# Splitting both matrices of the first expert in the router's pauses, in an fp32 encoder layer with 16 experts on one core

### What does this kernel compute?

```python
def group_limited_route(xt, w_router, b_router):
    scores = jax.nn.sigmoid((xt @ w_router).astype(jnp.float32))
    ...
    _, local = lax.top_k(in_group, TOP_K)          # top 2 of 16 experts, inside one group
    ...
def expert_block(args):                            # a block of 128 rows of one expert
    xblk, e = args
    hid = jax.nn.silu(xblk @ w_gate[e]) * (xblk @ w_up[e])     # 1024 -> 512
    return hid @ w_down[e]                                     # 512 -> 1024
...
y = jax.ops.segment_sum(yb * buf_g[:, None], buf_tok, num_segments=t + 1)[:t]
return y.reshape(bsz, seq, d)
```

### What does the change do?

The high parts of gate and up of expert 0 change buffers (gate in `whi[0]`, up in `whi[1]`), ACT does the router's exponential ahead of both, DVE makes the low parts of gate one chunk later in its chain and those of up (`first_lo(1, c)`) after the row indices, still in the router's phase. In the experts' phase DVE starts with the low part of gate of expert 1 instead of up of expert 0, ACT makes its high part ahead of the rows of expert 1, and the order on PE is as it was. The last down product goes to banks 0 and 1, does not wait for the copies of the one before out of banks 6 and 7, and DVE makes its left operand's low part (`dve_hT`) ahead of these copies.

```diff
             def router_act(act):
+                act.wait_ge(lg_psum, 1)
+                nc.scalar.activation(R[:, 0], psum[4][:, 0:NT * NE]..., ACT.Exp, scale=-1.0).then_inc(e_done, 1)
                 for part in range(2):
                     act.wait_ge(first_in[0][part], 16)
                     for c in range(CH):
-                        nc.scalar.activation(chunk(whi[1 - part], c), chunk(w[0][:, part], c), ACT.Copy).then_inc(w0_hi, 1)
-                    if part == 0:
-                        act.wait_ge(lg_psum, 1)
-                        nc.scalar.activation(R[:, 0], psum[4][:, 0:NT * NE]..., ACT.Exp, scale=-1.0).then_inc(e_done, 1)
+                        nc.scalar.activation(chunk(whi[part], c), chunk(w[0][:, part], c), ACT.Copy).then_inc(w0_hi, 1)
...
             def router_dve(dve):
...
-                first_lo(0)
-                first_lo(1)
                 dve.wait_ge(e_done, 1)
...
-                first_lo(2)
+                first_lo(0, 0)
                 dve.wait_ge(rk_psum, 1)
...
                 dve.sem_inc(list_in, 1)
-                first_lo(3)
+                for c in range(1, CH):
+                    first_lo(0, c)
...
                 dve.sem_inc(idx_done, 1)
+                for c in range(CH):
+                    first_lo(1, c)
...
             def pe_down(pe, s, m, u, first, banks=(6, 7)):
...
-                    pe.wait_ge(s["ye"], m * 2 + (h + 1))
+                    if banks[0] == 6:
+                        pe.wait_ge(s["ye"], m * 2 + (h + 1))
...
                 # PE, start of the experts' phase
-                    pe_up(pe, main, 0, 0, 1, CH)
+                    pe_up(pe, main, 0, 0, 1, CH, whi[1])
...
                 # ACT, start of the experts' phase
                     act_gate(act, main, 0, 0)
+                    split_hi(act, main, 0, 1, 0)
                     act_rows(act, main, 1)
-                    split_hi(act, main, 0, 1, 0)
+                    act.wait_ge(main["up_psum"], 1)
...
                 # DVE, the last step, and the start of the phase
                             split_lo(dve, main, 2, u, first)
+                            dve_hT(dve, main, m)
                             dve_out(dve, main, m - 1, i, 1 - u)
-                            dve_hT(dve, main, m)
...
-                            dve_out(dve, main, m, i, u)
+                            dve_out(dve, main, m, i, u, (6, 7) if ahead else (0, 1))
...
-                    dve.sem_inc(main["w_lo"], CH)
-                    split_lo(dve, main, 1, 0, CH)
+                    dve.sem_inc(main["w_lo"], 2 * CH)
+                    split_lo(dve, main, 0, 1, 2 * CH)
                     dve_hidden(dve, main, 0, 0)
                     dve_rows(dve, main, 1)
-                    split_lo(dve, main, 0, 1, 2 * CH)
                     pairs(dve, step)
```

More of the change, by code:

```diff
@@ L2129, in router_pe @@
                         pe.wait_ge(w0_lo, k // 2 + 1)
-                    for p_, (a, b) in enumerate(((xghi, whi[1]), (xghi, wlo[0][:, 0]), (xglo, whi[1]))):
+                    for p_, (a, b) in enumerate(((xghi, whi[0]), (xghi, wlo[0][:, 0]), (xglo, whi[0]))):
                         ins = nc.tensor.matmul(psum[2][:, :], a[:, k, :], b[:, k, :], start=(k + p_ == 0), stop=(k == KT - 1 and p_ == 2))
@@ L2134, in router_act @@
             def router_act(act):
+                act.wait_ge(lg_psum, 1)
+                nc.scalar.activation(R[:, 0], psum[4][:, 0:NT * NE].rearrange("p (n e) -> p n e", n=NT), ACT.Exp, scale=-1.0).then_inc(e_done, 1)
                 for part in range(2):
@@ L2137, in router_act @@
                     for c in range(CH):
-                        nc.scalar.activation(chunk(whi[1 - part], c), chunk(w[0][:, part], c), ACT.Copy).then_inc(w0_hi, 1)
-                    if part == 0:
-                        act.wait_ge(lg_psum, 1)
-                        nc.scalar.activation(R[:, 0], psum[4][:, 0:NT * NE].rearrange("p (n e) -> p n e", n=NT), ACT.Exp, scale=-1.0).then_inc(e_done, 1)
+                        nc.scalar.activation(chunk(whi[part], c), chunk(w[0][:, part], c), ACT.Copy).then_inc(w0_hi, 1)
                 for a in range(2):
@@ L2164, in first_max, with first_lo @@
                     link(V.tensor_tensor(oh, cand, least.unsqueeze(2).to_broadcast([P, NT, n_]), ALU.is_equal))
-                def first_lo(c):
-                    dve.wait_ge(w0_hi, c + 1)
-                    nc.vector.tensor_tensor(chunk(wlo[0][:, 0], c), chunk(w[0][:, 0], c), chunk(whi[1], c).bitcast(f32), ALU.subtract).then_inc(w0_lo, 1)
+                def first_lo(part, c):
+                    dve.wait_ge(w0_hi, part * CH + (c + 1))
+                    nc.vector.tensor_tensor(chunk(wlo[0][:, part], c), chunk(w[0][:, part], c), chunk(whi[part], c).bitcast(f32), ALU.subtract).then_inc(w0_lo, 1)
                 es = cst[:, K_SLOT:K_SLOT + NE]
@@ L2307, in pe_rows, with pe_up @@
                     ins.then_inc(s["xT_psum"], 1)
-            def pe_up(pe, s, m, u, part, first):
+            def pe_up(pe, s, m, u, part, first, high=None):
                 for k in range(KT):
@@ L2315, in pe_up @@
                         pe.wait_ge(s["w_lo"], first + (k // 2 + 1))
-                    hi, lo = whi[(1 - u, u)[part]][:, k, :], wlo[u][:, part, k, :]
+                    hi, lo = (whi[(1 - u, u)[part]] if high is None else high)[:, k, :], wlo[u][:, part, k, :]
                     for p_, (a, b) in enumerate(((xghi, hi), (xghi, lo), (xglo, hi))):
@@ L2325, in pe_hidden, with pe_down @@
                 ins.then_inc(s["hT_psum"], 1)
-            def pe_down(pe, s, m, u, first):
+            def pe_down(pe, s, m, u, first, banks=(6, 7)):
                 pe.wait_ge(s["hT_done"], m + 1)
@@ L2336, in pe_down @@
                         for p_, (a, b) in enumerate(((hhi, hi), (hhi, lo), (hlo, hi))):
-                            ins = nc.tensor.matmul(psum[6 + h][:, :], a[:, f, :], b[:, f, c], start=(f + p_ == 0), stop=(f == 3 and p_ == 2))
+                            ins = nc.tensor.matmul(psum[banks[h]][:, :], a[:, f, :], b[:, f, c], start=(f + p_ == 0), stop=(f == 3 and p_ == 2))
                     ins.then_inc(s["y_psum"], 1)
@@ L2369, in dve_hidden, with dve_out @@
                 dve.wait_ge(s["hid"], m + 1)
-            def dve_out(dve, s, m, q, u):
+            def dve_out(dve, s, m, q, u, banks=(6, 7)):
                 dve.wait_ge(s[f"stored{u}"], (q + 1) * 16)
@@ L2374, in dve_out @@
                     dve.wait_ge(s["y_psum"], m * 2 + (h + 3))
-                    nc.vector.tensor_copy(ye[:, u, h * F:(h + 1) * F], psum[6 + h][:, :]).then_inc(s["ye"], 1)
+                    nc.vector.tensor_copy(ye[:, u, h * F:(h + 1) * F], psum[banks[h]][:, :]).then_inc(s["ye"], 1)
             def dve_free(dve, s):
@@ L2520, in step @@
                             pe_rows(pe, main, m + 2, i + 1, u)
-                        pe_down(pe, main, m, u, first + (CH if ahead else 0))
+                        pe_down(pe, main, m, u, first + (CH if ahead else 0), (6, 7) if ahead else (0, 1))
                     for s in (main, over):
```

### What did one profiled run look like?

The page is one execution under the profiler, slowest core; times in us unless marked ns, Lnnn a source line. Parts: engine busy times, 40 slices in busy tenths (PEclk is TensorE's granted clock), DMA queues, the critical chain, the costliest instruction groups (busy, mean ns, idle before and its releaser), DMA issues. The chain is left out here.

```text
span 1659.6 us, 25807 instructions
## 1 busy us (share of the span) xinstructions
PE 1545.5 (93%) x9770; PEld 1293.6 (78%) x9786; DVE 988.4 (60%) x1456; ACT 702.0 (42%) x1235; POOL 337.5 (20%) x249
## 2 busy tenths in 40 slices
PE   8999999999999999999899999889989699999990
PEld 8999888888877778777688887768868578888870
DVE  5433267776666666653443443543255599999985
ACT  3222233333444544444322232224360267777762
POOL 0333133441444433342000000100001000001005
PEclk8999999999999999999999999999999699999995
DMA  8322221221311111212333334344201899999944
GB/s 267 79 70 73 66 76 51 76 65 30 85 50 41 52 41 50 52 47 57 118 99 90 101 89 142 124 149 126 81 3 35 334 350 398 399 400 399 398 171 165
DMA packets 219730, 228.08 MB, mean 137 GB/s; under 512 B 9600, under 2 KB 165376, under 8 KB 219520
## 3 DMA queue, kind: packets, MB, share of 16 engines
q1 hardware_dynamic: 216336, 214.89, 39.5%
q0 software_dynamic: 3312, 12.06, 2.0%
HBM read 210.68 MB, written 16.25 MB: 137 GB/s over the span
## 5 line engine op out<-in xcount | busy, mean ns | idle before, releaser
L260 PE MATMUL bank<-xres_lo,ring_lo 128*128 128x512 f32 x1088 | 409.6, 413 | 1.8 <-PEq L175 1.8
L260 PEld LDWEIGHTS bank<-xres_lo,ring_lo 128*128 128x128 f32 x1088 | 205.4, 189 | 46.2 <-issue 2.2
L260 PE MATMUL bank<-xT_lo,ring_lo 128*128 128x512 f32 x448 | 176.2, 393 | 0.0
L260 PE MATMUL bank<-m_yhi,ring_lo 128*128 128x512 f32 x384 | 123.4, 395 | 6.1 <-DVE yT_lo L1650 6.1
L241 ACT ACTIVATE ring_lo<-ring 128x1024 fp32r<-128x1024 f32 x80 | 84.3, 1057 | 87.4 <-PE bank L260 85.6
L246 POOL TENSOR_TENSOR ring_lo<-ring,rs_hi 128x1024 fp32r<-128x1024 f32 x32 | 78.8, 2480 | 208.7 <-ACT rs_hi L241 208.7
L275 PE MATMUL bank<-rs_hi,xres_lo 128*128 128x256 f32 x384 | 112.4, 293 | 6.0 <-issue 6.0
L246 POOL TENSOR_TENSOR ring_lo<-ring,ring_lo 128x1024 fp32r<-128x1024 f32 x36 | 85.9, 2385 | 138.1 <-ACT ring_lo L241 138.1
L275 PE MATMUL bank<-ring_lo,xres_lo 128*128 128x256 f32 x384 | 109.7, 286 | 0.0
L275 PE MATMUL bank<-rs_hi,xT_lo 128*128 128x256 f32 x384 | 109.7, 286 | 0.0
L246 DVE TENSOR_TENSOR ring_lo<-ring,ring_lo 128x1024 fp32r<-128x1024 f32 x44 | 53.8, 1226 | 69.6 <-ACT ring_lo L241 69.0
(11 more groups left out here) (471 smaller groups left out, 3708.0 us busy)
## 6 DMA issues: line engine op xcount, KB each, us to landing
ring<-in_mix_w_in SPq DMA_DIRECT2D x104, 512.0 KB, 3.9
yT<-in_moe_w_gate SPq DMA_DIRECT2D x8, 2048.0 KB, 12.9
yT<-in_moe_w_up SPq DMA_DIRECT2D x8, 2048.0 KB, 14.1
w<-in_moe_w_gate SPq DMA_DIRECT2D x8, 2048.0 KB, 14.7
yT<-in_moe_w_down SPq DMA_DIRECT2D x8, 2048.0 KB, 13.0
w<-in_moe_w_up SPq DMA_DIRECT2D x8, 2048.0 KB, 14.5
w<-in_moe_w_down SPq DMA_DIRECT2D x8, 2048.0 KB, 12.7
expert_rows<-e_ye SPq DMA_DIRECT2D x16, 512.0 KB, 10.0
```

The costliest lines, as they stand in the source:

```text
L260: ins = nc.tensor.matmul(bank[:, 0:cols], a, b[:, k, :], start=(k + m == 0), stop=(k == KT - 1 and m == 2))
```

### How fast was the old version?

| what | before |
|---|---|
| median time of three executions | 1661.28 us |
| the profiled execution's own time | 1661.6 us |
| its span in the profile | 1659.6 us |
| PE busy, of the span | 93% |
| experts' phase, PE busy in 1360 to 1608 us | 247.82 of 248 us, granted clock 1.00 |
| the same stretch, DVE busy | 245.78 of 248 us |
| the same stretch, ACT busy | 187.53 of 248 us |
| the same stretch, DMA share of its 16 engines | 0.98, 374 GB/s |
| 1325 to 1342 us, PE busy | 11.23 of 17 us, granted clock 0.90 |
| distance of two 128x512 matmuls at full clock | 0.23 us |
| 1608 to 1660 us, PE busy | 9.46 of 52 us |

### What was expected?

PE has no pause in the experts' loop, so only its waits at the two ends can move. Front 3.0 us and end about 3.1 us sum to 6.1 us, to 1655.2 us; predicted 1655.4 us, range 1652.6 to 1658.6.

### What happened to the run time?

New time over old: 0.997, so close to no change.

The changed kernel takes 1657.13 us (median of 18 executions, 1652.01 to 1659.99) against 1661.31 us before (18, 1657.17 to 1664.09). The ratio is 0.997, 95% interval 0.996 to 0.9979: 5.0 us less, with 3.5 to 6.6 us inside the interval; the two medians taken alone lie 4.2 us apart.

What follows compares the result with a forecast made beforehand.

Steps and rivals of the forecast that it cites:

- the front: End of the router and start of the experts' phase: PE's shorter waits and full clock at gate 1 give 3.0 us.
- the end: Last down product: PE's wait shrinks from 3.57 to 1.5 to 2.4 us and the half clock goes, about 3.1 us.
- 0.3 for up 0: Start of the experts' phase: up 0 starts at once after the barrier, near 1327.7 instead of 1328.03 us.
- 1.4 more for gate 1's start: Gate 1 starts at 1336.0 instead of 1337.71 us, 1.7 us sooner, of which 1.4 us come beyond up 0's 0.3.
- 1.3 for the clock: Gate 1: six matmuls at half clock, about 0.22 us more each, get the full clock after a wait of some 1.7 us.
- The barrier: Router's end: DVE's tail grows to about 1326.0 us, past PE's last matmul (1325.20), so it opens 0.8 us later.
- The feared delay of 3 to 4 us: DVE's longer router tail delays the barrier, full DMA gives back the rest: near 1663 us; no chance of its own given.
- The exponential: Router: done earlier, it takes some 0.3 us off the 4.6 us that four chunks add to DVE's work.
- The end, first term: Last down product: the two copies no longer stand ahead of the low part it waits for, 1.2 us.
- The end, second term: DVE comes 4.6 us less behind into the experts' loop, worth up to 1 us more at the last down product.
- The end, third term: Last down product: after a wait of 1.5 to 2.4 us the half clock should go, 1.4 us.

### Why the prediction held, and which of its terms did not

The forecast was 5.9 us less (1655.4 us of 1661.28 us); measured is a ratio of 0.997, 5.0 us less, and a median of 1657.13 us, inside the range of 1652.6 to 1658.6 us. The forecast was made of two halves: the front, which is the end of the router and the start of the experts' phase with expert 0's up product (up 0) and expert 1's gate product (gate 1), and the end, which is the last down product. The front held but for a small term. Of the end one term held and two failed. The range was wide enough to hold the result without these two, so that the hit doesn't speak for them: the front's 3.0 us and the 1.2 us of the term that held make 4.2 us, or 1657.1 us.

**The main cause: DVE's work for the first up product was taken out of the start of the experts' phase, and gate 1 follows sooner and at full clock.** The forecast for the front was 3.0 us: 0.3 for up 0, 1.4 more for gate 1's start, 1.3 for the clock. The two profiles show 1.30 us less between the first matmuls of up 0 and gate 1, and 1.27 us less in gate 1 itself (5.69 against 6.96 us), with 0.34 us ahead of them: 2.9 us. With the front changed and the end left as before, the kernel took 0.9981 of the time before (0.9971 to 0.9991), 3.2 us less. With DVE's four chunks of up 0 put back behind the barrier, and all else of the change kept, it took 0.9993 (0.9982 to 1.0005), and PE waited 2.78 us for gate 1's low part again. That the high part's buffer was free earlier gave only 0.16 us by itself (2.94 to 2.78 us). It is needed beside the other all the same, as far as the trace of before tells: there ACT's first high chunk of gate 1 was ready at 1336.40 us and DVE free for it at 1336.36 us, so that DVE could not have begun sooner with ACT's old buffer and order. No run moved the chunks without the buffers.

**Some 1.3 of these 2.9 us are the clock.** That the clock is worth something by itself was tried on its own: when the kernel before was only given transposes of a constant in PE's pauses ahead of gate 1 and of the last down product, and no wait was shortened, it took 0.9978 of its time (0.9966 to 0.999), 3.7 us less, and both products ran at full clock.

**The barrier.** It was said that DVE's longer tail would end 0.8 us after PE's last matmul and take most of what up 0 gains. It did: DVE ended at 1322.11 us, PE at 1321.28 us, and PE's pause there went from 2.83 to 2.73 us only. The split that was moved for up 0 brought up 0 0.1 us; the 1.3 us came to the product after it. The feared delay of 3 to 4 us didn't come (8.57 against 8.61 us from gate 0 to up 0), nor did DMA give anything back in the loop (264.70 against 264.77 us).

**The exponential.** It was given 0.3 us, and the two profiles show that. Over more executions it is less sure: the exponential starts 4.28 us after ACT's last copy ahead of the router in all four profiles with the new order, and 4.34, 4.43 and 4.71 us after it in the three with the old one, where it stands behind the four copies of gate's weights. So it gives 0.06 to 0.43 us, and gate 0 started 30.37 and 30.39 us after that copy in two kernels with the old order, sooner than in any with the new (30.49 to 30.91 us). No gain from this part is shown. The two low chunks of gate 0 that DVE made ahead of the exponential before, and now makes behind the row lists, delayed nothing: DVE's wait ahead of its next operation there went from 2.65 to 0.42 us.

**The end, first term, held: the pause.** The two copies out of the way were to give 1.2 us, and gave 1.20 us, in the whole change (3.57 to 2.37 us) and with the end changed alone (2.37 us as well). By time, the end changed alone is 0.9994 (0.9982 to 1.0006), which fits 1.2 us but isn't parted from zero.

**The end, second term, failed: DVE's head start.** The prediction said that DVE would come 4.6 us less behind into the loop and that this was worth up to 1 us at the end. It was worth nothing: the loop, from the transposes of `hidden` of expert 0 to those of expert 15, took 264.70 us against 264.77 us, and the pause at the end shrank by the two copies alone. The head start is gone before the first step is over. DVE was done with up 1's low part 0.70 us before PE's transposes of expert 0's `hidden` (1337.37 against 1338.07 us) instead of 0.94 us after them (1345.61 against 1344.67 us). It then stood 2.02 us for ACT's copy of these transposes, where it had stood 0.38 us, because its next operation needs it; that operation came 1.32 us after the transposes in both kernels. DVE's lines of before, low part of up 1 and next operation:

```profile
1340.98 4.63 DVE L2292 TENSOR_TENSOR w_lo<-w,e_whi 128x1024 fp32r<-128x1024 f32 x4
...
1345.99 0.69 DVE L2356 TENSOR_TENSOR e_hlo<-bank,e_hhi 128x512 fp32r<-128x512 f32 x1 [0.38 <-ACT e_hhi L2360]
```

DVE works its operations in a fixed order here, and a lead of 1.64 us was taken up by 1.64 us more of waiting at the first one that hangs on another engine.

**The end, third term, failed: the clock.** The prediction took it that a pause of 1.5 to 2.4 us would leave the full clock, worth 1.4 us. In the profile of the change the clock fell behind the 2.37 us all the same, and the last down product took 7.02 us from first to last matmul, as before. Of three profiles with this pause of 2.37 us two had the half clock and one the full clock (5.46 us); two with 3.56 and 3.57 us had the half clock, 8.17 and 7.02 us. So the term is not worth 1.4 us in every execution. How often each occurs, and what decides it, is open: five profiles don't tell it, and the timed runs aren't exact enough to part 1.5 us.

**Noise of the two profiles.** They differ by 7.6 us, 3.69 us of it ahead of the router, where no instruction changed. With the instructions of before, ACT's last copy ahead of the router lay at 1285.62, 1285.96 and 1288.48 us, with those of after at 1284.79 to 1288.95 us. The sum of the changed stretches, 4.18 us, leaves it out, and lies inside the 3.5 to 6.6 us of the timed runs. The front and the end changed each alone add up to 4.2 us by time (3.2 and 1.0), which the interval of the whole change holds too.

### What carries over to other kernels?

Ask of a wait not only how long it is but what clock stands behind it, and read the instruction lengths after it: here a front pause cost 2.94 us, and 1.27 to 2.67 us more in half-clock matmuls. Work moved ahead of a barrier delays the barrier by as much as its engine comes after the others (0.8 us here); look for its gain at the second product of the new phase and not only at the first. A lead of an engine that is busy in all of a loop is worth counting only up to its next operation that needs another engine.

### What did the runs show of the hardware?

PE's pauses and the clock behind them, in all seven profiles. Lengths are first matmul to the next product (up 0, gate 1) or to the last matmul (last down product); at full clock they are 5.6 to 5.7, 5.7 and 5.5 us. "Filled" means that PE was given 20 to 28 transposes of a constant in the pause; the pause given is then what is left of it. Bold lengths hold matmuls at half clock:

| profile | up 0: pause, length | gate 1: pause, length | last down: pause, length |
|---|---|---|---|
| before | 2.83, 5.70 | 2.94, **6.96** | 3.57, **7.02** |
| only the end changed | 2.83, 5.71 | 2.94, **8.37** | 2.37, 5.46 |
| the change, DVE's low part of up 0 put back behind the barrier | 2.83, 5.61 | 2.78, **6.99** | 2.37, **7.00** |
| only the front changed | 2.73, 5.57 | 1.77, 5.71 | 3.56, **8.17** |
| the change | 2.73, 5.61 | 1.75, 5.69 | 2.37, **7.02** |
| the change, end filled | 2.74, **8.39** | 1.14, 5.71 | filled, 0.19, 5.47 |
| before, gate 1 and end filled | 2.83, 5.70 | filled, 0.54, 5.74 | filled, 0.51, 5.48 |

A matmul of 128x512 follows the one before it by 0.23 us in the full clock and 0.43 us in the half clock, 1.2 of 2.4 GHz. Behind the three unfilled pauses of 1.14 to 1.77 us the clock stayed full; behind 2.4 to 3.6 us it fell in eight cases (bold) and stayed in seven, and the stretch cost 1.3 to 2.8 us. Which pauses are hit, and for how many matmuls, differs between executions of the same instructions. The length of the pause alone doesn't decide it: 2.73 to 2.83 us at the barrier had the half clock behind them in one profile of seven, 2.78 and 2.94 us ahead of gate 1 in three of three, and why is not shown. Nor need the fall come with the first matmul: behind one pause of 2.37 us (DVE's low part put back) the first five distances between matmuls of the last down product were 0.22 to 0.34 us, and the next eight 0.41 to 0.43 us. Transposes of a constant into a bank that nobody reads kept it full in three of three pauses.

The Trainium skill, page TensorE: Matmul & The Clock Gate, section "What's actually happening", puts the clock down to how busy the engine has been of late; the three filled pauses agree. The same page gives 426.7 ns from start to start at N = 512 for the cold array, in "Wait — 56ns, not 53.3ns?", and the traces agree with 0.43 us.
